# Experts: the down projection's first two weight pieces are multiplied half by half around the last turn

## The edit

The wait for the next expert's gathered tokens stays, and the turn of the last pair moves behind it. The left half of piece 0 is multiplied ahead of the last turn, the left half of piece 1 behind it and ahead of the wait for the copy, then the right halves of both. The other nine pieces go on as before. Matmuls and transposes are as many as before.

```diff
-                    turn_pair(i, e * NP + NP - 1)
-
                     if e < NE - 1:
                         pe.wait_ge(sig("xexp"), i * (2 * NE) + (2 * e + 4))
+
+                    def down(c, v, kk, a):
+
+                        kt = 2 * c + kk
+                        return mm3(ps[:, 2 + a, :], lambda s: hid[s][:, kt, :],
+                                   lambda s: v[s][:, kk, a * 512:(a + 1) * 512], kt == 0, kt == KF - 1)
+
+                    vs = []
+                    for c in range(2):
+                        vs.append(expert_weights(i, e * CPE + KF + c, "p (k c) -> p k c", k=2))
+                        pe.wait_ge(sig("moe_hidden"), i * (NE * NP) + (e * NP + c + 3))
+                        for kk in range(2):
+                            down(c, vs[c], kk, 0)
+                        if c == 0:
+                            turn_pair(i, e * NP + NP - 1)
                     pe.wait_ge(sig("moe_turned"), i * (NE * NP) + (e * NP + NP + 1))
-                    for c in range(KF // 2):
+                    for c in range(2):
+                        for kk in range(2):
+                            m = down(c, vs[c], kk, 1)
+                        m.then_inc(sig("moe_down"), 1)
+                    for c in range(2, KF // 2):
                         v = expert_weights(i, e * CPE + KF + c, "p (k c) -> p k c", k=2)
+                        pe.wait_ge(sig("moe_hidden"), i * (NE * NP) + (e * NP + c + 3))
                         for kk in range(2):
-                            kt = 2 * c + kk
-                            if kk == 0:
-                                pe.wait_ge(sig("moe_hidden"), i * (NE * NP) + (e * NP + c + 3))
                             for a in range(2):
-                                m = mm3(ps[:, 2 + a, :], lambda s: hid[s][:, kt, :],
-                                        lambda s: v[s][:, kk, a * 512:(a + 1) * 512], kt == 0, kt == KF - 1)
+                                m = down(c, v, kk, a)
                         m.then_inc(sig("moe_down"), 1)
```

## The computation

```python
def swiglu(t, w1, w3, w2):
    return (jax.nn.silu(t @ w1) * (t @ w3)) @ w2      # 1024 -> 2816 -> 1024

def moe_swiglu(h, w_router, b_router, w1, w3, w2):
    ...
    for e in range(N_EXPERTS):
        ye = combine[:, e:e + 1] * swiglu(t, w1[e], w3[e], w2[e]).astype(jnp.float32)
        y = ye if y is None else y + ye
```

## The kernel as it stood

| what | value |
|---|---|
| time, median of 3 runs | 2636.97 us (2635.79 to 2639.02) |
| span of the profiled execution | 2627.7 us |
| mean granted TensorE clock | 0.969 |
| PE busy, whole span | 2466.1 us (94%) |
| 1800 to 2600 us (experts): PE / VectorE / ScalarE / GpSimd busy | 788.30 / 671.63 / 564.16 / 219.44 us of 800.00 |
| the same stretch: granted clock, DMA share | 1.00, 0.89 |

### Profiler output for the unedited kernel

The page is one execution under the profiler, slowest core; times in us unless marked ns, Lnnn a source line. Parts: engine busy times, 40 slices in busy tenths (PEclk is TensorE's granted clock), DMA queues, the critical chain, the costliest instruction groups (busy, mean ns, idle before and its releaser), DMA issues.

```text
span 2627.7 us, 37418 instructions
## 1 busy us (share of the span) xinstructions
PE 2466.1 (94%) x14360; PEld 2050.4 (78%) x14384; DVE 1659.5 (63%) x1724; ACT 1274.4 (48%) x1512; POOL 532.7 (20%) x406
## 2 busy tenths in 40 slices
PE   7999999999999998779999979879999999999997
PEld 5658998768997865568889968577888887887886
DVE  6556774546775566643222256657888888888886
ACT  5454344544433445432222133536677676677674
POOL 1003541002532000022002530002232232222321
PEclk9999999999999999789999989888999999999998
DMA  5575654554552310012222213015989899899894
GB/s 193 203 262 185 226 208 148 191 202 167 209 209 93 128 57 1 17 50 97 99 98 93 87 63 115 25 67 211 343 335 351 336 342 346 335 346 354 323 365 174
DMA packets 71327, 502.74 MB, mean 191 GB/s; under 512 B 8176, under 2 KB 8688, under 8 KB 11248
## 3 DMA queue, kind: packets, MB, share of 16 engines
q1 hardware_dynamic: 70128, 496.75, 51.7%
q0 software_dynamic: 1024, 3.61, 0.4%
HBM read 499.28 MB, written 1.05 MB: 190 GB/s over the span
## 4 chain that ended last, share of the span: by engine, by line
PE 84%; DVE 9%; ACT 4%; issue 2%; POOL 1%; DMA 0%; DVEq 0%; ACTq 0%; SPq 0%; PEldq 0%
PE ps L410 81%; DVE ring_r L2088 1%; PE ps L450 1%; DVE h L2066 1%; POOL h_r L1338 1%; DVE areaA L2058 1%; PE ps L1162 1%; DVE h L2064 1%; ACT ring_hi L1452 1%; DVE h L2068 1%; ACT h L1530 1%; DVE areaB L2561 0%; DVE temp L2151 0%; PE ps L553 0%; DVE h L2646 0%
## 5 line engine op out<-in xcount | busy, mean ns | idle before, releaser
L1452 ACT ACTIVATE ring_hi<-ring 128x2048 fp32r<-128x2048 f32 x427 | 807.5, 1893 | 502.4 <-PE ps L410 497.1
L2816 DVE TENSOR_TENSOR ring_r<-ring,ring_hi 128x2048 fp32r<-128x2048 f32 x264 | 625.1, 2373 | 119.0 <-ACT ring_hi L1452 115.0
L410 PE MATMUL ps<-ring_hi,extra_r 128*128 128x512 f32 (+2 forms) x1808 | 610.7, 394 | 32.6 <-DVE ring_r L2088 20.1
L2088 DVE TENSOR_TENSOR ring_r<-ring,ring_hi 128x2048 fp32r<-128x2048 f32 (+3 forms) x163 | 387.9, 2380 | 219.5 <-ACT ring_hi L1452 205.2
L410 PE MATMUL ps<-extra_r,ring_hi 128*128 128x256 f32 (+1 forms) x1432 | 463.5, 324 | 20.9 <-POOL h_r L1338 19.5
L410 PE MATMUL ps<-extra_r,ring_r 128*128 128x256 f32 (+1 forms) x1432 | 457.6, 320 | 0.0
L410 PE MATMUL ps<-h_r,ring_hi 128*128 128x256 f32 (+2 forms) x1400 | 445.2, 318 | 0.0
L410 PEld LDWEIGHTS ps<-ring_hi,extra_r 128*128 128x128 f32 x1808 | 343.2, 190 | 110.3 <-DVE ring_r L2088 23.1
L410 PE MATMUL ps<-ring_r,extra_r 128*128 128x512 f32 (+2 forms) x1104 | 426.5, 386 | 0.0
L410 PEld LDWEIGHTS ps<-extra_r,ring_hi 128*128 128x128 f32 x1432 | 273.1, 191 | 44.3 <-POOL h_r L1338 22.0
L410 PEld LDWEIGHTS ps<-extra_r,ring_r 128*128 128x128 f32 x1432 | 273.1, 191 | 19.1
(11 more groups left out here) (352 smaller groups left out, 3322.5 us busy)
## 6 DMA issues: line engine op xcount, KB each, us to landing
ring<-in_experts SPq DMA_DIRECT2D x264, 1024.0 KB, 4.9
ring<-in_stream SPq DMA_DIRECT2D x202, 1024.0 KB, 4.9
ring<-in_stream SPq DMA_DIRECT2D x6, 512.0 KB, 3.6
ring<-in_stream SPq DMA_DIRECT2D x2, 576.0 KB, 3.6
res<-in_xT SPq DMA_DIRECT2D x1, 1024.0 KB, 5.8
res<-in_ctxT POOLq DMA_DIRECT2D x1, 1024.0 KB, 7.8
h<-in_consts POOLq DMA_DIRECT2D x2, 512.0 KB, 4.8
out_xT<-h SPq DMA_DIRECT2D x4, 256.0 KB, 2.2
```

The costliest lines, as they stand in the source:

```text
L410: return pe.matmul(o, l, r, start=start, stop=stop, skip_group_check=True)
L1452: return act.activation(dst, src, ACT.Copy)
L2088: L.tell(TTN(ring_lo[:, s, 0:n], ring[:, s, 0:n], ring_hi[:, j % HIS, 0:n].bitcast(F32), ALU.subtract), "weights_lo")
L2816: TTN(ring_lo[:, s, :], ring[:, s, :], ring_hi[:, j % HIS, :].bitcast(F32), ALU.subtract).then_inc(sig("weights_lo"), 1)
```

## Measured

New time over old: 1.0029, so close to no change.

The kernel with the change is 0.29% slower. It takes 2639.93 us (median of 20 runs, 2634.97 to 2644.48); the kernel before, measured beside it, 2632.48 us (median of 20 runs, 2627.74 to 2640.31). The ratio is 1.0029, with a 95% interval of 1.0021 to 1.0036.

What follows compares the result with a forecast made beforehand. TensorE was taken to bound the expert part; about 0.3 us gained per expert was given back by the first piece's later release, net -0.1 to +0.1 us, so 2637.0 us, no change, range 2633.5 to 2640.5.

Steps and rivals of the forecast that it cites:

- TensorE sets the pace, with 1.85 us of gaps per turn: Expert part: TensorE bounds; 0.87 us for the last pair's SwiGLU plus 0.98 us for its tile copy, 14.8 us over eight experts.
- The first gap takes the six matmuls, the second does not: Around the last pair's transposes: six matmuls (1.38 us) fit the first gap; in the second TensorE waits about 1.6 us.
- The split ready at about 3.2 us after the last SiLU: Second piece's low part on VectorE: started behind the last SwiGLU product, taking 2.3 to 2.5 us, ready at about 2072.15.
- The sum: Balance of gains and losses per expert: net -0.1 to +0.1 us, at most 1 us in all.
- the forecast gain of 0.3 us on the first two pieces: Down projection on TensorE: first two pieces done at 2076.3 instead of 2076.7, about 0.3 us gained per expert.
- The start of the fourth piece hardly moves: First piece's release and the following split move by about 1.0 us; fourth piece starts near 2079.5, before at 2079.44.
- The slower side: Late release costs 0.7 us more per expert, through a GpSimd-lengthened split or second late piece: 2642.6 us, chance 0.06.

## Afterwards

### Why the prediction failed on the direction and still held the time

The forecast was 2637.0 us, no change, with 0.87 on a ratio within 0.2%. Measured were 2639.93 us and 0.29% slower (0.21 to 0.36%).

The main cause: the change asks for the second weight piece right behind the turn (the transposes of an expert's last pair), but VectorE makes that piece's low part, its split, only behind the last SwiGLU product. The two short gaps per expert (0.87 and 0.98 us around the transposes) became one of 1.92 us, and the delayed release of the first piece added a second one of 0.40 us. With only the first piece begun early and the second left whole behind the turn, the kernel took 2623.14 us, ratio 0.9967, instead of 2639.93 us, ratio 1.0029. "The expert part" is the time from the first gather's matmul to ScalarE's start on the last expert's output, in one profiled execution each.

- **TensorE sets the pace, with 1.85 us of gaps per turn: right.** Filling only the first gap left 0.64 us standing (a wait for the turned tile's copy) and made the expert part 8.85 us shorter, 1.11 us per expert for 1.21 us less of gaps. Gaps there are paid nearly in full.
- **The first gap takes the six matmuls, the second does not: right.** The transposes followed the six matmuls without a wait. Behind them TensorE waited for exactly the instruction that was named, VectorE's split of the second piece.
- **The split ready at about 3.2 us after the last SiLU: too early, the first term mis-sized.** The sum took 2.3 to 2.5 us for the split, the durations of others in the stage. It takes 2.74 us here, where GpSimd has begun to split a turned tile 0.02 us earlier, and TensorE starts at 3.55 us. The rows of before held this already: two splits there had 5.48 us together, the first 2.74 us and the second 2.65 us. With it went the forecast gain of 0.3 us on the first two pieces: they are done 7.82 us after the SiLU instead of 7.72 us, 0.1 us later.
- **The start of the fourth piece hardly moves: this is the step that failed.** The prediction let the release of the first piece slip by 1.0 us and the fourth piece start at nearly its old time, 10.5 us after the last SiLU. ScalarE saw the release 1.49 us later (6.70 instead of 5.21 us), and the fourth piece began at 10.99 us instead of 10.50 us; TensorE was free for it at 10.59 us and waited 0.40 us. Of the 0.5 us between forecast and release, 0.3 us are the longer split and 0.1 us is a restart cost (a matmul behind a wait is followed after 0.34 us instead of 0.23 us); the last 0.1 us is not placed. That restart cost comes a second time at the fourth piece. So 0.3 us gained and given back became 0.6 us lost (0.49 + 0.11) by the rows of one turn.
- **The clock was not in the sum.** In the profile with the change the granted clock fell, at two of eight turns, 0.6 and 1.5 us after the 1.92 us gap. It was at its upper level (2.4 GHz) before the gap and in the first matmuls behind it; then matmuls started 0.43 us apart, at the lower level (1.2 GHz), for about 3.4 us. With seven matmuls that feed nothing placed in the gap it stayed up at all eight turns, and the expert part was 2.70 us shorter. The Trainium skill ("TensorE: Matmul & The Clock Gate", section "What's actually happening") says that the throttled clock is the default and that activity lifts it; the fall behind a gap, and its absence where the gap was filled, agree with that.
- **The size.** The expert part is 8.23 us longer in the profiles: 5.53 us (0.69 us per expert) remained with the clock held up, and 2.70 us is the clock. The rows of one turn account for 0.6 of the 0.69 us. The medians differ by 7.45 us. The slower side was named in the prediction, 0.7 us per expert with a split lengthened by GpSimd and a late release, but with a chance of 0.06. That was too little for a balance of several terms, of which one was off by 0.3 us and the next by 0.5 us, all paid eight times.
- **Why the time still fell in the range: luck.** The forecast of 2637.0 us was the median of three runs of the kernel before. More runs put that kernel at 2632.5 us. The range of 2633.5 to 2640.5 us holds 2639.93 us because the base was 4.5 us high; around the right base the same range ends at 2636.0 us and misses it.

Two theories fell. It is not the later turn or the halving of a piece: both stay in the faster kernel that begins only the first piece early. And it is not the order of TensorE's instructions as such: with VectorE making the second piece's low part ahead of the product, the same TensorE program took 2628.04 us, ratio 0.9982. That order alone, without TensorE's change, gave 1.0053.

What stays open: the late release was not priced by a run of its own. Its 0.40 us are read from the timeline, where the chain of waits leads to it, and both kernels that took the 1.92 us gap away took the late release with it. The clock's average share over many executions is not resolved either: 2640 against 2638 us, the medians without and with the added matmuls, have overlapping intervals.

### What to carry to other kernels

Work moved into a gap must have its inputs ready in that gap: look up, on the engine that makes them, what stands ahead of them in program order, and move only what is made earlier (here the first piece, worth 0.33%, and not the second). Price the instruction at its own place, beside what runs there on the other engines, not by a duration from elsewhere. Follow the release of the buffer too: dividing two pieces in halves and doing both left halves first tells the first buffer free one half piece later, and with three buffers and 0.8 us to spare (before, the fourth piece's low part was ready at 2078.64 and asked for at 2079.45) that came back three pieces on.

### What the runs showed of the hardware that was not expected

- Where a VectorE split and a GpSimd operation overlap at this turn, the one that starts second takes longer. VectorE's split of 128x2048 float32 takes 2.29 us with GpSimd idle. It takes 2.74 us behind the last product, where GpSimd's operation began 0.02 us ahead of it (2075.83 and 2075.85); that one keeps its 0.61 us. The next split began 0.02 us ahead of GpSimd's operation (2079.14 and 2079.16) and took 2.29 us, with GpSimd at 2.75 us. GpSimd's operations on 128x256, 0.61 to 0.74 us otherwise, take 2.66 to 2.75 us when they start early in a split, and end 0.5 to 0.6 us after it:

```profile
2075.83 0.61 POOL L1409 TENSOR_TENSOR areaA_r<-areaA,cst 128x256 fp32r<-128x256 f32 x1 [4.53 <-ACT areaA L1998]
2076.53 2.66 POOL L1412 TENSOR_TENSOR areaB_r<-areaA,areaA_r 128x256 fp32r<-128x256 f32 x1
2079.16 2.75 POOL L1409 TENSOR_TENSOR areaA_r<-areaA,cst 128x256 fp32r<-128x256 f32 x1
```

  (Timeline of GpSimd with the change.) The Trainium skill ("GPSIMD Engine Reference", section "Architecture") says that the two engines share their SBUF port; these durations agree, though no run here varied the port alone.
- One pause of TensorE of 1.92 us, in a stretch that is otherwise without a gap, was followed by a lowered clock at two of eight turns. Two pauses of 0.87 and 0.98 us with two transposes between them were never, in the profile of the kernel before. With VectorE's order alone changed, pauses of 1.89 us ahead of the transposes and 0.98 us behind them also were at two of eight.
- A matmul of 128x512 behind a wait is followed after 0.31 to 0.34 us instead of 0.23 us: 0.31 us in the kernel before, 0.34 us with the change, after waits of 1.76 and of 0.23 us alike.
